# RWKV scan with a tile every six slots and exchanged chunk banks; S5 projection from x put in order by ScalarE

## The chip, the cores and the metric

The kernel runs on all eight cores of one Trainium2 chip, in one launch. The time is device microseconds of the slowest core, from its first to its last instruction with what little lies around it. The trace is one profiled execution, read on its slowest core.

## The reference

Two layers of a decoder run on a prompt of 1024 tokens (model width 1024) and on eight groups of four sample tokens, with shared weights. Layer 0 splits its width in two: an RWKV-7 time mixing of 8 heads x 64, and an S5 state space of 32 groups x 16 channels with 64 complex states each. Both take one input projection of the normalised x.

```python
def step(S, inp):                       # RWKV, per token and head
    r_t, w_t, k_t, v_t, kk_t, a_t = inp
    sa = jnp.einsum('bhvk,bhk->bhv', S, kk_t)
    S = (S * w_t[:, :, None, :]
         - sa[..., None] * (kk_t * a_t)[:, :, None, :]
         + v_t[..., None] * k_t[:, :, None, :])
    return S, jnp.einsum('bhvk,bhk->bhv', S, r_t)

z = h @ W['w_in_ab']                    # mixer input
za, u = z[..., :D_A_PROJ], z[..., D_A_PROJ:]   # u goes to S5
```

The output of the RWKV part is normalised per head and gated; S5 runs as a complex diagonal scan over u. Layer 1 is differential attention. An MLP follows each mixer, and a norm ends the whole. All is fp32.

## The kernel before

Every core computes layer 0 for the whole prompt and one sample group (1028 columns); layer 1 is divided by rows after its keys and values. The order of work is written by hand: one program per engine, and a semaphore step for each hand-over (`when` waits for a step, `sig` raises it). The change lies in two stretches of layer 0.

**The RWKV scan.** The 8 heads are 4 pairs (`N_PAIR`), a pair's 1024 tokens are 8 tiles of 128 tokens, so there are 32 tiles g. A tile is two chunks of 64 tokens. It passes 13 stages in 13 slots: `S_TM` (0, products of keys, two masks on VectorE), `S_D2`, `S_D4`, `S_D8`, `S_F` (1 to 4, an inverse by repeated squaring; stage 1 also transposes four operands to bank 4, and ScalarE copies them out as `tm_ready`), `S_L1`, `S_L2`, `S_M1`, `S_M2` (5 to 8, two block levels), `S_XY`, `S_ZQ` (9, 10), and `S_C0`, `S_C1` (11, 12), which apply chunk 0 and chunk 1 to the running state. In `S_L1` PE also forms a key-value product in bank 4, which ScalarE copies out as `rhs_ready`. Stages 0 to 10 of different tiles are independent; the state goes from chunk to chunk. Tile n starts in slot 7n (`TILE_LAG` = 7), so slots 0 to 5 of each seven hold a stage of two tiles, the seventh only stage 6 of one. `slots()` yields for each slot the tiles and what stands around them, and PE, VectorE and ScalarE go through the same list in the same order: first the stages, then `post` (normalisation and gate of a finished half pair, five steps and five later), `prep` (ten slots of preparation of the next half pair: cumulated decay, exponentials, norms), `few` (the 26 steps of the sample tokens, in the last pair), and fillings from `PLAN`: in pairs 0 to 2 the 72 projections of the next pair ("z", one matmul of 342 or 344 columns each, two records in the trace), then strips of the adaLN modulation (1 MB of weights each); in the last pair strips only, one every four slots. `fill_plan` spreads the projections over the slots of a pair up to 13 before its end.

Banks: tile g uses banks 2p and 2p+1 (b and c, p = g mod 2), and all tiles share bank 4 (a). Chunk 0 of the state step puts its products in bank a, chunk 1 in bank b. `rw_free` of g is raised when VectorE has read the output of chunk 1; `o_read` of g and chunk when it has read that chunk's.

**The S5 projection.** After the scan come 18 units (`u_unit`), two halves of 256 output columns each: one unit for the 4 sample tokens, eight for q = 0 to 7. Unit q takes as stationary operand every eighth token from q on, a step of 8 values in SBUF, and the weights as moving operand: 8 matmuls of 256 columns, 16 records. The first three stand in the post of the last half pair, the rest between strips and transposes for S5. VectorE meanwhile works out powers and rotations for S5 (`vector_s5`), starts them on `s5_turned`, and waits for the copy of the last unit before it goes on to the second powers, then makes the matrices for which PE's `left_y` waits.

## Time and profile before

| | us |
|---|---|
| median of 3 runs (2293.11 to 2464.59) | 2294.84 |
| the profiled execution | 2298.29 |
| its span, slowest of 8 cores (2262.6 to 2296.5) | 2296.5 |
| PE busy in the span | 2140.8 (93%) |
| VectorE busy | 1224.6 (53%) |
| ScalarE busy | 660.3 (29%) |
| the scan, from its first masks to its last post | 173 to 733 |
| the S5 projection | 733 to 824.5 |

PE is TensorE's matmuls, PEld its weight loads, DVE is VectorE, ACT is ScalarE. Busy times are unions of records; the end of a matmul is modelled and includes its way through the array. A row such as "x8" stands for eight records merged. L979 is the matmul helper, so all products have that line, and names tell them apart: `h_buffer,weight_ring` are the projections of the scan, `weight_ring,h_buffer` the S5 units, `msk` the masks. `<-DVE work` after a bracketed number means that the idle time ahead of the row was ended by a VectorE result.

### The profile page before, as it was taken

The numbers are of one execution on the slowest core, as the hardware profiler recorded it, in microseconds if no ns is written. First come the engines' busy times: TensorE is split into PE (matmuls) and PEld (weight loads), VectorE is DVE, ScalarE is ACT, GpSimd is POOL, SyncE is SP. The second block draws the span as 40 slices with busy tenths as digits, with TensorE's granted clock in tenths as the row PEclk, the third lists the DMA queues.
The fourth block names the chain that finished last, engine by engine and source line by source line (L and its number), as shares of the span: only waits on it lengthen the run. The fifth ranks groups of instructions, "written<-read, shape, count | busy, mean of one in ns | idle before, by whom it ended". The sixth has DMA issues, their size and how long they took to land.

```text
span 2296.5 us, 46218 instructions; the slowest of 8 cores (2262.6 to 2296.5 us)
## 1 busy us (share of the span) xinstructions
PE 2140.8 (93%) x20081; PEld 1838.8 (80%) x20081; DVE 1224.6 (53%) x2311; ACT 660.3 (29%) x1136; POOL 73.8 (3%) x133
## 2 busy tenths in 40 slices
PE   6999999898888998899999999999999899999997
PEld 4655565555555887698999999999999799878897
DVE  3226666666564889425544554455445883443412
ACT  4423333444333233413212111111111322433201
POOL 1000000000000300000000000000000000111000
PEclk8878999999778999899999999999999999999999
DMA  9310310303332320120111111111111122324695
GB/s 280 101 37 2 94 48 20 121 12 118 97 95 94 77 93 20 51 97 19 56 55 38 37 56 56 37 37 56 56 37 37 37 74 79 121 96 156 197 272 156
DMA packets 150381, 185.13 MB, mean 81 GB/s; under 512 B 4494, under 2 KB 139061, under 8 KB 149924
## 3 DMA queue, kind: packets, MB, share of 16 engines
q1 hardware_dynamic: 142712, 162.06, 23.0%
q0 software_dynamic: 6576, 19.48, 2.9%
q8 instruction: 158, 2.59, 0.5%
q10 hardware_dynamic: 892, 0.65, 0.1%
q14 instruction: 43, 0.35, 0.1%
HBM read 176.02 MB, written 6.14 MB: 79 GB/s over the span
## 4 chain that ended last, share of the span: by engine, by line
PE 73%; DVE 16%; issue 7%; ACT 3%; ACTq 1%; POOL 0%; DVEq 0%; POOLq 0%
PE banks L979 70%; DVE x_buffer L1980 3%; PE banks L983 3%; DVE work L1974 3%; DVE mix_buffer L1974 2%; DVE w_lo L1974 2%; DVE work L1980 1%; ACT work L2937 1%; DVE h_buffer L1980 1%; DVE work L1983 1%; ACTq L2950 0%; ACT L2937 0%; DVE mix_buffer L2850 0%; DVE mix_buffer L1980 0%; DVE h_buffer L1974 0%
## 5 line engine op out<-in xcount | busy, mean ns | idle before, releaser
L1980 DVE SCALAR_TENSOR_TENSOR x_buffer<-banks,modT,x_buffer 128x684 f32<-128x684 f32 (+2 forms) x408 | 234.5, 575 | 134.7 <-PE banks L979 123.1
L1974 DVE TENSOR_TENSOR work<-work 128x64 f32<-128x64 f32 (+7 forms) x208 | 110.7, 532 | 305.6 <-ACT work L2937 300.0
L979 PE MATMUL banks<-h_hi,w_hi 128*128 128x342 f32 (+1 forms) x1152 | 245.9, 321 | 6.9 <-DVE h_lo L1980 5.7
L979 PE MATMUL banks<-h_buffer,weight_ring 128*128 128x342 f32 (+1 forms) x672 | 251.5, 513 | 0.0
L979 PE MATMUL banks<-h_hi,w_lo 128*128 128x342 f32 (+1 forms) x1152 | 245.3, 320 | 0.0
L979 PE MATMUL banks<-h_lo,w_hi 128*128 128x342 f32 (+1 forms) x1152 | 245.1, 320 | 0.0
L979 PEld LDWEIGHTS banks<-work 64*64 64x64 f32 (+3 forms) x3838 | 134.7, 145 | 117.3 <-issue 42.6
L979 PE MATMUL banks<-work 64*64 64x64 f32 (+4 forms) x3838 | 191.9, 261 | 38.1 <-DVE work L1983 16.0
L979 PEld LDWEIGHTS banks<-h_hi,w_hi 128*128 128x128 f32 x1152 | 193.8, 189 | 10.4 <-issue 6.6
L979 PEld LDWEIGHTS banks<-h_hi,w_lo 128*128 128x128 f32 x1152 | 194.6, 189 | 0.0
L979 PEld LDWEIGHTS banks<-h_lo,w_hi 128*128 128x128 f32 x1152 | 193.9, 189 | 0.0
L979 PEld LDWEIGHTS banks<-h_buffer,weight_ring 128*128 128x128 f32 x672 | 132.7, 210 | 72.4 <-issue 17.7
L2937 ACT ACTIVATE work<-banks 128x256 f32<-128x256 f32 (+5 forms) x134 | 65.9, 492 | 426.6 <-PE banks L979 423.5
L979 PE MATMUL banks<-hidden_hi,w_hi 128*128 128x342 f32 (+1 forms) x768 | 164.6, 322 | 6.9 <-DVE x_buffer L1980 6.9
L2940 ACT CAST w_hi<-weight_ring 128x2048 fp32r<-128x2048 f32 (+1 forms) x56 | 86.3, 1541 | 271.1 <-PE banks L979 269.3
L979 PE MATMUL banks<-hidden_lo,w_hi 128*128 128x342 f32 (+1 forms) x768 | 163.6, 321 | 0.0
L979 PE MATMUL banks<-hidden_hi,w_lo 128*128 128x342 f32 (+1 forms) x768 | 162.8, 320 | 0.0
L979 PE MATMUL banks<-work,weight_ring 128*128 128x132 f32 x1280 | 148.6, 279 | 7.7 <-DMA weight_ring<-in_w_up 3.9
L979 PEld LDWEIGHTS banks<-work,weight_ring 128*128 128x128 f32 x1280 | 146.5, 192 | 9.9 <-DMA weight_ring<-in_w_up 5.0
L979 PEld LDWEIGHTS banks<-hidden_hi,w_hi 128*128 128x128 f32 x768 | 128.2, 189 | 11.5 <-DVE x_buffer L1980 11.3
L979 PEld LDWEIGHTS banks<-hidden_hi,w_lo 128*128 128x128 f32 x768 | 130.3, 189 | 0.0
L979 PEld LDWEIGHTS banks<-hidden_lo,w_hi 128*128 128x128 f32 x768 | 129.4, 188 | 0.0
(321 smaller groups left out, 3011.8 us busy)
## 6 DMA issues: line engine op xcount, KB each, us to landing
weight_ring<-in_w_ada SPq DMA_DIRECT2D x48, 1024.0 KB, 7.1
weight_ring<-in_w_up SPq DMA_DIRECT2D x32, 1024.0 KB, 5.6
weight_ring<-in_w_down SPq DMA_DIRECT2D x32, 1024.0 KB, 5.0
weight_ring<-in_diff_w_qkv SPq DMA_DIRECT2D x12, 1024.0 KB, 6.0
weight_ring<-in_w_out SPq DMA_DIRECT2D x8, 1024.0 KB, 6.6
weight_ring<-in_w_in_ab SPq DMA_DIRECT2D x12, 512.0 KB, 5.1
x_spill<-x_buffer SPq DMA_DIRECT2D x1, 4112.0 KB, 24.0
x_buffer<-x_spill SPq DMA_DIRECT2D x1, 4112.0 KB, 15.6
```

The lines of the kernel that those rows point to most:

```text
L979: return nc.tensor.matmul(out, lhsT, rhs, start=start, stop=stop)
L983: return nc.tensor.transpose(out, in_, m.ident[0:k, 0:k])
L1974: do(v.tensor_tensor(out, x, y, op), *steps)
L1980: do(v.scalar_tensor_tensor(out=out, in0=x, scalar=s, in1=y, op0=o1, op1=o2), *steps)
L1983: do(v.tensor_copy(out, x), *steps)
L2937: do(nc.scalar.activation(out, x, f, bias=bias, scale=scale, **kw), *steps)
L2940: do(nc.scalar.copy(out, x), *steps)
```

## The change

Tiles start every six slots. Slot 0 of each six then holds three stages (12, 6 and 0 of three tiles), the others two. Post and prep move with it. Chunk 0 takes bank b and chunk 1 bank 4. Stage 0 waits for the output of chunk 0 of tile g-2 to be read, and the transposes of stage 1 for that of chunk 1. The key-value product and its copy move from stage 5 to stage 3. Chunk 1 waits for `rhs_ready` of the next tile; chunk 0 no longer waits for `tm_ready` of the next.

For S5, ScalarE copies the eight tiles of the normalised x so that the tokens of one q stand side by side. It does so in 18 half copies (16 with a step of 8 values on the reading side, 2 plain) in the slots of `ORDER_AT`, 145 to 179, all in the last pair. Tile 0 goes to a free buffer (`spare`), each further tile to the place of the one before, and tile 0 from the free buffer to the last place; `u_unit` reads them in that order, q after q without a step, and the first unit waits for `h_ordered`.

```diff
-N_TILE, N_STAGE, TILE_LAG = TP // P, 13, 7
+N_TILE, N_STAGE, TILE_LAG = TP // P, 13, 6
-POST = dict(zip((7, 8, 9, 10, 11, 19, 20, 21, 22, 23),
+POST = dict(zip((7, 8, 9, 10, 11, 15, 16, 17, 18, 19),
+ORDER_AT = {(N_PAIR - 1) * TILE_LAG * N_TILE + TILE_LAG * (i // 3) + (1, 4, 5)[i % 3]: divmod(i, 2) for i in range(2 * KT + 2)}
...
-        old = (n - 1, i + TILE_LAG) if 0 < n <= N_ALL and i + TILE_LAG < N_STAGE else None
-        new = (n, i) if 0 <= n < N_ALL else None
+        tiles = [(n - back, i + TILE_LAG * back) for back in (2, 1, 0) if 0 <= n - back < N_ALL and i + TILE_LAG * back < N_STAGE]
...
+        self.spare = self.LWA[:, 0, 0, :]
...
+            if i == 0:
+                pe.wait_ge(*when("h_ordered", KT))
             if q < 8:
-                out, cols = banks[:, i % 4, 0:256], slice(q, TP, L8)
+                out, cols = banks[:, i % 4, 0:256], slice(q * P, q * P + P)
...
-                last = mm(out, m.hT[:, k, cols], m.wblock(n)[:, k, :], k == 0, k == KT - 1)
+                last = mm(out, m.hT[:, (k - 1) % KT, cols], m.wblock(n)[:, k, :], k == 0, k == KT - 1)
...
     if stage == S_TM:
         if g >= 2:
-            pe.wait_ge(*when("rw_free", g - 2))
+            pe.wait_ge(*when("o_read", g - 2, 0))
...
         if g:
             pe.wait_ge(*when("rhs_ready", g - 1))
+        if g >= 2:
+            pe.wait_ge(*when("rw_free", g - 2))
...
         across(1, one_and_power, power(FACTOR)).then_inc(*sig("pe", ("d8", g)))
+        pe.wait_ge(*when("tm_ready", g))
+        for h, ch in units:
+            cs = HALF[ch]
+            last = mm(cell(a, ch, h), m.G4[cs, p, h, A_KK, :], TM[cs, p, 2, HALF[h]])
+        last.then_inc(*sig("pe", ("kk_v", g)))
...
-        if stage == S_L1:
-            pe.wait_ge(*when("tm_ready", g))
-            if g:
-                pe.wait_ge(*when("o_read", g - 1, 0))
...
-        bank, k = (a, b)[ch], g % N_TILE
+        bank, k = (b, a)[ch], g % N_TILE
         if ch == 0:
             pe.wait_ge(*when("zt_ready", g))
             pe.wait_ge(*when("q_copied", g))
-            if g + 1 < N_ALL:
-                pe.wait_ge(*when("tm_ready", g + 1))
+        elif g + 1 < N_ALL:
+            pe.wait_ge(*when("rhs_ready", g + 1))
...
+        def order_h(i, half):
+            src, dst = (m.hT[:, i, :] if i < KT else m.spare), (m.hT[:, (i - 1) % KT, :] if i else m.spare)
+            if i == KT:
+                t = slice(half * HW, HW if not half else T)
+                cp(dst[:, t], src[:, t], *([("h_ordered", i)] if half else []))
+                return
+            js = slice(half * L8 // 2, (half + 1) * L8 // 2)
+            cp(dst[:, 0:TP].rearrange("p (j c) -> p j c", j=L8)[:, js, :],
+               src[:, 0:TP].rearrange("p (c j) -> p j c", j=L8)[:, js, :])
+            if half:
+                cp(dst[:, TP:T], src[:, TP:T], ("h_ordered", i))
...
+            if s in ORDER_AT:
+                order_h(*ORDER_AT[s])
...
-    elif stage == S_L1:
+    elif stage == S_D8:
         ac.wait_ge(*when("kk_v", g))
```

## Rows read from the trace of the kernel before

**Rows 1.** Five windows: window, us, busy per engine (count), clock, DMA share, GB/s
```profile
173.00:313.00 140.00, 129.11 (x2208) 81.67 (x2207) 91.60 (x237) 53.09 (x114) 0.00 (x0) 0.89 0.20 58
313.00:453.00 140.00, 127.82 (x2121) 81.01 (x2122) 92.27 (x234) 54.84 (x117) 0.00 (x0) 0.94 0.19 58
453.00:593.00 140.00, 126.48 (x2120) 80.87 (x2124) 92.28 (x234) 55.05 (x118) 3.23 (x6) 0.91 0.23 70
593.00:733.00 140.00, 110.47 (x2116) 79.17 (x2108) 84.12 (x239) 47.53 (x110) 0.72 (x1) 0.76 0.32 101
733.00:808.00 75.00, 75.00 (x371) 63.84 (x370) 55.35 (x162) 23.34 (x61) 19.54 (x34) 0.99 0.27 59
```

**Rows 2.** Waits of PE in the scan, 173:733: us in total, times, longest
```profile
PE banks L979 <- DVE work L1983: 16.0, 21, 1.7
PE banks L979 <- DVE work L1974: 14.7, 19, 2.2
```

**Rows 3.** Timeline of PE, pair 1: start, us, operation, count
```profile
329.04 0.34 PE L979 MATMUL banks<-work 64*64 64x64 f32 x8
329.31 1.42 PE L979 MATMUL banks<-h_buffer,weight_ring 128*128 128x344 f32 x4
330.66 0.34 PE L979 MATMUL banks<-msk,work 64*64 64x64 f32 x8
```

**Rows 4.** Timeline of PE, drain of the last tile; bracket: idle before and its end
```profile
721.98 0.34 PE L979 MATMUL banks<-work 64*64 64x64 f32 x8 [0.75 <-DVE work L1983]
...
722.93 0.34 PE L979 MATMUL banks<-msk,work 64*64 64x64 f32 x8
...
724.00 0.34 PE L979 MATMUL banks<-work 64*64 64x64 f32 x8 [0.61 <-DVE work L1983]
...
724.83 0.48 PE L979 MATMUL banks<-mix_buffer,work 64*64 64x128 f32 x2 [0.48 <-DVE work L1974]
```

**Rows 5.** VectorE by form, 313:453: count, busy us, mean ns, idle before
```profile
L1974 DVE TENSOR_TENSOR work<-banks,msk 128x512 f32<-128x512 f32 x8 | 5.5, 692 | 1.6 <-PE banks L979 0.6
...
L1974 DVE TENSOR_TENSOR mix_buffer<-banks,msk 128x384 f32<-128x384 f32 x8 | 4.5, 558 | 0.3
...
L1983 DVE COPY work<-banks 128x256 f32<-128x256 f32 x16 | 6.8, 424 | 10.8 <-PE banks L979 10.5
...
L1974 DVE TENSOR_TENSOR work<-work,banks 128x128 f32<-128x128 f32 x16 | 4.6, 288 | 9.8 <-PE banks L979 9.6
...
L1980 DVE SCALAR_TENSOR_TENSOR work<-banks,mix_buffer,work 128x64 f32<-128x64 f32 x15 | 4.3, 284 | 3.1 <-PE banks L979 2.8
...
L1974 DVE TENSOR_TENSOR mix_buffer<-banks,work 128x64 f32<-128x64 f32 x16 | 3.6, 224 | 0.6
...
L2512 DVE TENSOR_TENSOR_SCAN x_buffer<-mix_buffer,x_buffer 128x512 f32<-128x512 f32 x2 | 2.4, 1224 | 0.1
```

**Rows 6.** Timeline of PE's loads and products, first S5 units
```profile
734.87 2.46 PEld L979 LDWEIGHTS banks<-weight_ring,h_buffer 128*4 128x4 f32 x12 [0.25 <-issue]
...
738.30 4.09 PEld L979 LDWEIGHTS banks<-weight_ring,h_buffer 128*128 128x128 f32 x16 [0.24 <-issue]
...
738.73 3.96 PE L979 MATMUL banks<-weight_ring,h_buffer 128*128 128x256 f32 x16
```

**Rows 7.** Timeline of PE, a stream of contiguous loads, 2133 on
```profile
2133.29 14.64 PE L979 MATMUL banks<-work,weight_ring 128*128 128x132 f32 x128 [0.94 <-DVE work L1980]
```

**Rows 8.** Timeline of VectorE at the end of the S5 projection
```profile
825.19 0.07 DVE L2825 MEMSET h_buffer<- 64x8 f32 x1 [2.71 <-ACT x_buffer L2940]
...
831.05 3.03 DVE L1980 SCALAR_TENSOR_TENSOR h_buffer<-ident,work,banks 128x128 f32<-128x128 f32 x8
```

**Rows 9.** The window 757:822.5, columns as in rows 1
```profile
757.00:822.50 65.50, 65.50 (x445) 57.56 (x443) 59.98 (x142) 16.40 (x53) 13.68 (x26) 0.96 0.21 58
```

**Rows 10.** ScalarE by form, 593:733, SBUF to SBUF
```profile
L2937 ACT ACTIVATE x_buffer<-x_buffer 128x512 f32<-128x512 f32 x7 | 4.4, 631 | 0.2
```

**Rows 11.** Timeline of PE, stage 1 behind the masks
```profile
699.03 0.34 PE L979 MATMUL banks<-mix_buffer,work 64*64 64x64 f32 x8 [1.37 <-DVE mix_buffer L1974]
```

More of the change, by code:

```diff
@@ L421, in slots @@
         step = s - SAMPLE_FIRST if 0 <= s - SAMPLE_FIRST < SAMPLE_STEPS else None
-        yield s, old, new, prep, post, step
+        yield s, tiles, prep, post, step
 def fill_plan():
@@ L1249, in u_unit @@
             for k in range(KT):
-                last = mm(out, m.hT[:, k, cols], m.wblock(n)[:, k, :], k == 0, k == KT - 1)
+                last = mm(out, m.hT[:, (k - 1) % KT, cols], m.wblock(n)[:, k, :], k == 0, k == KT - 1)
             last.then_inc(*sig("pe", ("u_done", i), *([("weights_used", n)] if i % U_HALF == U_HALF - 1 else [])))
-        for s, old, new, prep, post, step in slots():
+        for s, tiles, prep, post, step in slots():
             if s == 1 - PREP_LEAD:
                 free_banks()
-            for tile in (old, new):
-                if tile:
-                    tensor_rwkv_stage(pe, led, m, mm, tr, *tile)
+            for tile in tiles:
+                tensor_rwkv_stage(pe, led, m, mm, tr, *tile)
             tensor_rwkv_around(pe, led, m, mm, prep, post)
@@ L1503, in tensor_rwkv_stage @@
         across(1, lambda xs, y: m.G3[xs, p, y, 1 + lv, :], power(FACTOR)).then_inc(*sig("pe", ("level_p1", g, lv)))
-        if stage == S_L1:
-            pe.wait_ge(*when("tm_ready", g))
-            if g:
-                pe.wait_ge(*when("o_read", g - 1, 0))
-            for h, ch in units:
-                cs = HALF[ch]
-                last = mm(cell(a, ch, h), m.G4[cs, p, h, A_KK, :], TM[cs, p, 2, HALF[h]])
-            last.then_inc(*sig("pe", ("kk_v", g)))
     elif stage in (S_L2, S_M2):
@@ L2170, in _ @@
         late = ()
-        for s, old, new, prep, post, step in slots():
-            for tile in (old, new):
-                if tile:
-                    vector_rwkv_stage(led, m, V_, *tile)
+        for s, tiles, prep, post, step in slots():
+            for tile in tiles:
+                vector_rwkv_stage(led, m, V_, *tile)
             if post:
@@ L2481, in vector_rwkv_stage @@
         ch = stage - S_C0
-        q, bank = 2 * k + ch, (a, b)[ch]
+        q, bank = 2 * k + ch, (b, a)[ch]
         Q, _, D = (m.QTD[:, 2 * p + ch, i, :] for i in range(3))
@@ L3150, in _ @@
         late = ()
-        for s, old, new, prep, post, step in slots():
-            for tile in (old, new):
-                if tile:
-                    scalar_rwkv_stage(ac, led, m, act, cp, *tile)
+        def order_h(i, half):
[9 more added lines that the diff above has]
+                cp(dst[:, TP:T], src[:, TP:T], ("h_ordered", i))
+        for s, tiles, prep, post, step in slots():
+            for tile in tiles:
+                scalar_rwkv_stage(ac, led, m, act, cp, *tile)
             fill(late)
```

2 lines of the change are left out of this document (1 added, 1 removed).

## The prediction, made before the change was run

> **What bounds the kernel now.** Five windows of the slowest core come first [rows 1]: one for each of the four head pairs of the scan, 140 us of 56 slots each, so 2.5 us a slot, and one for the S5 input projection. The reader should compare PE's busy column with the length of the window. The first three pairs keep PE busy for 129.1, 127.8 and 126.5 of 140 us, the last for 110.5. PE's idle time is thus 10.9 + 12.2 + 13.5 = 36.6 us in 168 slots (0.22 us a slot) and 29.5 us in the 56 of the last pair (0.53). VectorE is busy for 84 to 92 us, ScalarE for 48 to 55. The list of waits then says what ended PE's idle time in the scan [rows 2]: VectorE's results; its copies and its plain tensor operations alone stand for 16.0 + 14.7 = 30.7 of the 66.1 us, in 40 short stalls. The scan is therefore bound by PE's own stream in pairs 0 to 2 (the next pair's projections alone are 144 records at 1.42 / 4 us [rows 3], 51 us a pair), with stops for VectorE's answers between slots, and by the round trip PE, VectorE, PE in pair 3, which has no projections to fill with and whose granted clock is 0.76 against 0.89 to 0.94. In the fifth window PE is busy for all of its 75 us.
>
> About 2.0 us of 2298.3 us lie outside the span of 2296.5. The three runs have their median at 2294.84, 3.5 us under the profiled execution. I take the sum off both alike.
>
> **Part 1: a tile every six slots.** The 13 stages of a tile stay, their instructions stay, and so do the projections (now over 35 slots of a pair instead of 43), strips, prep and post. Only the number of slots falls, 7 x 32 = 224 to 192, before a tail of 16 as now. So no busy time goes; what can go is what a slot costs beyond its work. The slot that vanishes is the seventh, where only stage 6 of one tile runs. Two places show its price. Inside pair 1 it begins at 329.03 and the next one at 330.66, 1.63 us, in which the projections take 1.42 us to the end of their last record [rows 3]. Moved elsewhere they take about as long again, so it frees 0.2 us; up to 0.5 if four records append in 4 x 0.29 us. Add what PE idles per slot there, 0.22 us. That gives 0.2 to 0.7, and I choose 0.4, since VectorE has to do the same work in fewer slots. For 24 tiles: 24 x 0.4 = 9.6 us (bounds 5 and 17). In pair 3, without projections, the drain of the last tile shows the price of a slot that holds one tile: starts at 721.98, 722.92, 724.00 and 724.83, so 0.94, 1.08 and 0.83 us [rows 4]. Mean 0.95; 8 x 0.95 = 7.6 us (bounds 8 x 0.3, if stage 6 lengthens the slot it moves to by PE's 0.34 and VectorE's 0.29, and 8 x 2.5 = 20, if a whole slot of today's length goes).
>
> What becomes heavier is slot 0 of each six: stage 12 of tile n-2, stage 6 of n-1 and stage 0 of n. VectorE prepares the state while PE forms its product, then does 0.28 + 0.22 behind it, 0.29 for stage 6 and the two masks, 0.69 + 0.56 [rows 5]: with the preparation some 2.5 us, against 0.42 + 1.25 = 1.7 now. In every 24 slots one of these also has the 1.22 us scan of prep [rows 5]. PE needs the masks only for stage 1 of n, which stands behind its projections and stage 7; 72 projections in 35 slots put 2 x 2 records or 1.2 to 1.4 us there beside PE's tile work, so the 2.5 us just fit in pairs 0 to 2 and lack, as an estimate, 0.5 us in pair 3, while slot 4 gives up a state update for the two shorter additions of stage 10. The ten slots of prep become fuller by 0.24 tile, some 1.9 us of VectorE work each half pair; its stalls there are why I stay at 0.4 and not 0.7.
>
> **Part 2: exchanged banks and moved waits.** Chunk 0 goes to bank b, chunk 1 to bank 4. Stage 0 of g+2 then waits for the read of chunk 0, one slot back, not for chunk 1, which is in its own slot. Without this, a lag of six would put VectorE's chunk 1 read between stage 12 and stage 0 in one slot. The key-value product moves from stage 5 to stage 3, so bank 4 is free by slot 5. Each new wait has its producer two or three slots back (tm_ready, rhs_ready) or first in VectorE's slot before. Stage 1's transposes now wait for the chunk 1 output of two tiles ago; behind them on PE stand that slot's projections, and behind those everything. But they stand behind gram_masked, which VectorE gives later than that read. Cost 0; bounds 0 and, if that read is late by its own 0.22 us [rows 5] in each tile, 7 us. The products and copies of the key-value step are the same in number and size. On SyncE nothing moves; the strips' loads of 1 MB come every four slots, 8.8 us apart for 10, with DMA busy for 0.32 of the last pair [rows 1].
>
> **Part 3: ordered x for S5.** Today each q takes the stationary operand in steps of 8 values. Its 16 weight loads take 4.09 us in all, start to start about 0.25, and 16 products of 256 columns 3.96 us [rows 6]: the loads set the pace, 0.244 us apiece. The unit with a four-column stationary operand runs 12 loads in 2.46 us, 0.205 each [rows 6]; there the products of 256 columns set the pace. A contiguous 128-column load costs at most 14.64 / 128 = 0.114 us in a stream [rows 7], under the products. So a full unit should fall from 16 x 0.245 to 16 x 0.21, by 0.55 us at most; 16 units, 8.8 us, and I take 0.45 each, 7 us. Not all of it reaches the end. VectorE finishes its rotations 2.71 us before the last projection is copied, at 825.19 - 2.71 = 822.5, and everything after, up to the matrices that left_y waits for at 831.05 + 3.03 = 834.1, is its own work [rows 8]. From 757 to 822.5 it is busy for 60.0 of 65.5 us [rows 9], so PE's gain can't pull it forward much. Two full units lie ahead of s5_turned, on which VectorE's work starts, and give it 0.9 us. Part 3 is worth 0.9 + 2.7 = 3.6 us (bounds 2 and 9).
>
> This hides 18 half copies on ScalarE in slots 145 to 179, in pair 3. A copy of 128x512 from SBUF to SBUF takes 0.63 us there [rows 10]; with steps of 8 on the reading side, double is my bound, from the factor of two of the weight loads. So 11 to 23 us more on an engine busy for 47.5 of 140 [rows 1], behind the slot's own stage items, in slots 1, 4 and 5, after which no ScalarE stage item is due (slots 0, 2) or the next is a slot away. The first projection waits for the last copy, some 20 slots earlier. Cost 0; if that cover is gone, 18 x 0.63 = 11 us.
>
> The Trainium skill (SBUF — State Buffer, Door 1: The DMA port swizzle) says that SBUF has 16-byte cachelines and that each access that crosses to a new line pays; a step of 8 fp32 is 32 bytes. The weight loads agree (0.244 against 0.114). The same rule speaks against the change: it charges ScalarE's copies, which would be the 23 us end of the term above, still hidden in 140 us.
>
> **Part 4: the clock.** It is 0.94 in pair 1, 0.76 in pair 3, the pair in which PE idles most [rows 1]. The same work in less time leaves fewer gaps. If pair 3 came to 0.94, its 110.5 us of PE time would shrink by 110.5 x (1 - 0.76 / 0.94) = 21 us at most, so the bounds are 0 and 21. A tile in six slots thins the gaps by a seventh: I take 2.
>
> Sum: 9.6 + 7.6 + 3.6 + 2 = 22.8, say 23 us. 2298.3 - 23 = 2275; from the median, 2294.8 - 23 = 2272.
>
> **Rivals.** (A) The slot is the unit of cost: 32 slots x 2.5 us = 80 us, 2215. For it: VectorE and ScalarE have room. Against: PE is busy for 127 of 140 in three of four pairs, and none of that goes. A half-way form is likelier, in which the clock stays up and the stops of 0.22 and 0.53 us in today's slots close too: 24 x 1.1 + 8 x 2.2 + 7 = 51 us, 2244. Chance 0.08 for the whole, 0.17 for half of the way. (B) Slower: slot 0 with three tiles. If the masks of stage 0, now last of three on VectorE, arrive late, PE stalls at stage 1 in each of 32 tiles. It decides from 0.6 us a tile, what the vanished slot pays on average; at 1.5 us a tile the scan grows by 32 x 0.9 = 29 us less 4 for S5, 2320. For it: stage 1's stall behind the same masks, 1.37 us at 699.0 [rows 11]. Against: only pair 3 lacks filling. Chance 0.08. (C) The scan gives nothing, since PE's stream and prep bound it, and only S5's 3.6 us are left: 2291. Chance 0.17. (D) ScalarE's copies sit in the way of state copies in pair 3 and eat 11 us: 2283, 0.08. A reordered x that is waited for at the first projection would show there too. My forecast: 0.42.
>
> **How the numbers follow.** Likeliest 2272. Range 2238 to 2300: it takes in C, D and the half-way form of A, and leaves out the far end of A and B. Two per cent, what a measurement of this kernel can tell from no change, is 46 us, under 2249: reached by A (0.08) and by most of the half-way form (0.14 of 0.17). Slower by as much is over 2341, the worse half of B. Faster 0.22, same 0.74, slower 0.04.
>
> **What would show it.** Distance between the first masks of tiles 8 apart: 140 us now; 135 to 137 right, 120 is A, over 140 is B. PE's idle time per pair under 12 us. A full S5 unit of 16 products at 3.4 to 3.5 us, and VectorE's idle time of 2.7 us before its memset gone, with PE now waiting for VectorE before left_y. What makes the forecast wrong is above all the number 0.4: a per-slot cost that the trace shows only as a remainder.

## The result and the profile after

The changed kernel takes 2290.73 us (median of 20 runs), the kernel before 2298.76 us in the same comparison (20 runs). The ratio is 0.9969, interval 0.9958 to 0.9981, so 7 us are gained (4.4 to 9.7). The forecast was 23. The direction was right and the size three times too large. It is a difference that a spread of 2% would hide; only many runs side by side show it. Ratio and interval take only executions in the faster of two states that every version of this kernel falls into; in the slower one it takes some per cent longer.

First, windows of the kernel after on its slowest core, cut where [rows 1] are cut by stage: four head pairs (from the first masks of a pair's first tile to those of the next pair's; the last from tile 24 to tile 31), the drain from the last tile's masks to the first S5 unit, and the S5 units. Columns as in [rows 1].

```profile
165.25:288.70 123.45, 112.12 (x1983) 72.59 (x1982) 84.09 (x213) 50.42 (x106) 0.00 (x0) 0.91 0.24 64
288.70:425.17 136.47, 123.52 (x2121) 79.97 (x2120) 92.28 (x234) 56.03 (x117) 0.00 (x0) 0.96 0.21 60
425.17:561.96 136.79, 122.75 (x2133) 79.56 (x2132) 92.29 (x235) 56.04 (x117) 3.23 (x6) 0.96 0.22 65
561.96:683.90 121.94, 97.90 (x1954) 70.06 (x1954) 79.97 (x226) 65.00 (x125) 0.72 (x1) 0.78 0.32 94
683.90:709.50 25.60, 20.59 (x367) 13.98 (x366) 11.23 (x36) 5.88 (x18) 0.00 (x0) 0.70 0.42 127
709.50:794.60 85.10, 85.10 (x552) 65.39 (x552) 65.69 (x171) 26.23 (x72) 19.54 (x34) 0.94 0.24 59
```

Pairs 1 and 2 take 136.5 and 136.8 us, inside the forecast's 135 to 137. PE's idle time in them, the length less its busy column, is 13.0 and 14.0 us, not under 12: it did not fall. What fell is PE's busy time (127.8 and 126.5 before, 123.5 and 122.8 now), though its instructions are the same. The granted clock beside it rose from 0.94 and 0.91 to 0.96. A higher clock shortens busy time for the same work; whether it is the whole of it is looked at below.

All later tables are means over the eight cores of one profiled execution, in us. "Scan" is the first masks to the last, "drain" the last masks to the first S5 unit, "S5" the first unit to the first GLU product.

| kernel | scan | pair 0 | pair 1 | pair 2 | tiles 24 to 31 | drain | S5 |
|---|---|---|---|---|---|---|---|
| before | 531.8 | 125.5 | 138.6 | 139.2 | 128.6 | 22.5 | 201.5 |
| before again (b_again) | 529.2 | 122.8 | 138.9 | 140.1 | 127.3 | 21.8 | 201.5 |
| after | 517.9 | 122.1 | 137.0 | 136.8 | 122.0 | 25.6 | 199.7 |
| after again (r_after) | 518.9 | 120.7 | 138.0 | 136.6 | 123.7 | 25.1 | 201.6 |

Scan -12, drain +3, S5 -1 make 10 us by these two executions of each, a little over the timed 4.4 to 9.7; with more executions it is 8 (see below). From the GLU product to the end after's first execution is longer by 11 us than before's, its second by nothing: that stretch differs between executions, not between kernels.

### The profile page after: what moved, and what is told of

Same layout as the page of the kernel before. It is cut to its first block, busy times and chain, and to the rows that moved or that the text cites. A ratio compares the mean times of both kernels' runs of the same rounds, so it can differ in the third digit from the quotient of the medians.

```text
span 2288.3 us, 46246 instructions; the slowest of 8 cores (2262.9 to 2288.3 us)
## 1 busy us (share of the span) xinstructions
PE 2134.8 (93%) x20081; PEld 1840.1 (80%) x20081; DVE 1224.8 (54%) x2311; ACT 683.7 (30%) x1164; POOL 73.8 (3%) x133
## 4 chain that ended last, share of the span: by engine, by line
PE 67%; DVE 20%; issue 7%; ACT 3%; ACTq 1%; DMA 0%; POOL 0%; DVEq 0%; POOLq 0%
PE banks L980 65%; DVE work L1975 4%; DVE mix_buffer L1975 3%; DVE x_buffer L1981 3%; PE banks L984 3%; DVE w_lo L1975 2%; DVE work L1981 2%; DVE work L1984 1%; DVE h_buffer L1981 1%; ACT work L2937 1%; ACT L2937 1%; DVE x_buffer L1975 1%; DVE work L1978 1%; ACTq L2950 0%; DVE x_buffer L1978 0%
## 5 line engine op out<-in xcount | busy, mean ns | idle before, releaser
L980 PE MATMUL banks<-h_buffer,weight_ring 128*128 128x342 f32 (+1 forms) x672 | 230.4, 480 | 0.3 <-issue 0.3
L980 PEld LDWEIGHTS banks<-work 64*64 64x64 f32 (+4 forms) x3838 | 122.2, 141 | 95.5 <-issue 43.0
L980 PE MATMUL banks<-work 64*64 64x64 f32 (+5 forms) x3838 | 173.4, 254 | 25.5 <-DVE work L1975 11.9
L980 PEld LDWEIGHTS banks<-h_buffer,weight_ring 128*128 128x128 f32 x672 | 124.5, 196 | 67.8 <-issue 15.1
L980 PE MATMUL banks<-work,weight_ring 128*128 128x132 f32 x1280 | 158.9, 291 | 3.7 <-ACT mix_buffer L2940 1.4
L980 PEld LDWEIGHTS banks<-work,weight_ring 128*128 128x128 f32 x1280 | 157.5, 204 | 5.1 <-ACT mix_buffer L2940 1.7
L980 PEld LDWEIGHTS banks<-hidden_hi,w_hi 128*128 128x128 f32 x768 | 128.6, 189 | 11.5 <-DVE x_buffer L1981 11.3
```

The source lines that it names most:

```text
L980: return nc.tensor.matmul(out, lhsT, rhs, start=start, stop=stop)
```

## The experiments

**One part at a time.** Four kernels: after unaltered, and each part alone.

> The changed kernel once more, unaltered, for a second trace. Two theories of where the forecast gain of 23 us went. Clock theory: the two stretches after the changed code that were longer in the first trace, from the GLU products to the first MLP product (+5 us in the mean of the cores) and the last stretch of own rows (+4.4 us), were longer by the clock of that one execution; then here they are at their lengths of before (162.5 and 355.3 us) and the span is 2270 to 2276. Sizes theory: the scan and S5 give only 8 us in all whatever the clock does later; then the time is again 0.3% below before and the scan from first to last masks is 518 us again.

> The kernel before, a tile every seven slots, with only x put in order by ScalarE for the S5 products. VectorE-cap theory: PE's 16 full units go from 3.96 to about 3.5 us (-6 to -8 us in the projection), but PE then waits for VectorE and the stretch from the last unit to the GLU products grows by 3 to 4 us: net -2 to -4 us, ratio 0.9983 to 0.9990. Rival, copies in the way: ScalarE's 18 copies lengthen the last pair by 5 us or more and the net is zero or slower. Rival, full gain: -7 us, 0.997.

```
before, with Part 3 of the change only:
+ORDER_AT = {...}
...
-                out, cols = banks[:, i % 4, 0:256], slice(q, TP, L8)
+                out, cols = banks[:, i % 4, 0:256], slice(q * P, q * P + P)
```

> The changed kernel without the ordering of x: the units take every eighth token again. If the parts add up and the forecast's sizes hold: -19 us (0.9915). Sizes from the comparison of the two traces: -11 us (scan -14, drain +3), 0.995. If the copies cost time in the last pair, its 7 tiles here take less than the 122.0 us of the changed kernel.

```
after, without Part 3:
-ORDER_AT = {...}
...
-                out, cols = banks[:, i % 4, 0:256], slice(q * P, q * P + P)
+                out, cols = banks[:, i % 4, 0:256], slice(q, TP, L8)
...
```

> A tile every seven slots with only the exchanged banks, the moved waits and the key-value product in stage 3. Forecast: 0 to +7 us, 0. If the new waits cost something by themselves, a pair takes more than 138.6 us here; if they are free, 138 to 139 and a ratio of 1.000 +- 0.001.

```
the kernel just above, with
-N_TILE, N_STAGE, TILE_LAG = TP // P, 13, 6
+N_TILE, N_STAGE, TILE_LAG = TP // P, 13, 7
-POST = dict(zip((7, 8, 9, 10, 11, 15, 16, 17, 18, 19),
+POST = dict(zip((7, 8, 9, 10, 11, 19, 20, 21, 22, 23),
```

| kernel | ratio to before | scan | pair 0 | pair 1 | pair 2 | tiles 24 to 31 | drain | S5 |
|---|---|---|---|---|---|---|---|---|
| r_after | 0.9973 [0.9932, 1.0014] | 518.9 | 120.7 | 138.0 | 136.6 | 123.7 | 25.1 | 201.6 |
| e_order_only | 0.9988 [0.9952, 1.0023] | 528.1 | 121.7 | 139.2 | 139.8 | 127.3 | 22.0 | 200.6 |
| e_lag6_only | 0.9990 [0.9951, 1.0029] | 517.8 | 121.0 | 137.4 | 136.6 | 122.8 | 25.4 | 202.0 |
| e_banks_only | 1.0001 [0.9959, 1.0043] | 536.3 | 124.1 | 142.4 | 140.2 | 129.6 | 22.0 | 201.3 |

The timed ratios can't separate parts of 1 to 4 us: their intervals are twice that wide. The lengths of the stages can. Three things stand out: the longer drain comes with the lag; the ordering of x is worth about 1 us, not 3.6; and the exchange of banks, for which the forecast took zero, makes the scan longer.

**Is the exchange's cost real, and which half of it?**

> The kernel before, unaltered, profiled again, so that its stages can be held against those of the part kernels in one state of the chip. If the bank exchange is neutral, the stretch from the first masks to the last (531.8 us in the first profile of before, mean of the cores) comes out near the 536 of the kernel that has the exchange alone; if the exchange costs the 4 us that it seems to, it comes out at 530 to 532. Drain from the last masks to the first S5 unit 22 to 22.5 us in either case; ratio 1.000 +- 0.003.

> The kernel before (a tile every seven slots) with one half of the exchange: kk_v and ScalarE's copy of it moved from stage 5 to stage 3, without the wait for the output's reader, and the first state chunk waiting for rhs_ready of the next tile instead of tm_ready; the banks of the two chunks as before. Theory (the moved kk_v puts work and a wait for ScalarE into the slots that are already full): first to last masks 534 to 537 us, as in the kernel with both halves (536.3), against 528.1 to 531.8 without. Rival (the swapped banks cost it): 528 to 532. Third: the 6.6 us were the spread of single executions, then either kernel reads 528 to 532.

```
 before:
     elif stage == S_D8:
...
+        pe.wait_ge(*when("tm_ready", g))
+        for h, ch in units:
+            cs = HALF[ch]
+            last = mm(cell(a, ch, h), m.G4[cs, p, h, A_KK, :], TM[cs, p, 2, HALF[h]])
+        last.then_inc(*sig("pe", ("kk_v", g)))
-        if stage == S_L1:
...
-                pe.wait_ge(*when("tm_ready", g + 1))
+                pe.wait_ge(*when("rhs_ready", g + 1))
-    elif stage == S_L1:
+    elif stage == S_D8:
         ac.wait_ge(*when("kk_v", g))
```

> The kernel with the exchanged banks and a lag of 7 once more, unaltered. Real cost of the exchange: first to last masks 534 to 538 us again, with pairs 1 and 2 either near 134.5 (full clock) or near 144.9 (clock falls twice), as in the first reading. Spread only: 528 to 532.

Measured scans: 529.2 for b_again, 535.7 for the early kk_v alone, 534.0 for the exchange again. So three readings with the early kk_v have 534.0 to 536.3, three without it at the same lag 528.1 to 531.8: means 535.3 and 529.7, 5.6 us. Of these, 2.2 lie in pair 0, which swings most from core to core of one execution (120.5 to 128.3 us in before); beyond pair 0 the three without it take 406.3, 406.3 and 406.4 us and the three with it 407.9 to 412.1. The moved product, with its copy and its waits, carries the cost; the swapped banks add nothing that can be seen.

PE's idle time in the scan separates the kernels more sharply than the lengths do (us, means over eight cores and the executions of each row, range of the executions in brackets; "at half clock" is twice what the granted clock lacks of 1, times the length):

| | scan | PE busy | PE idle | at half clock |
|---|---|---|---|---|
| lag 7, kk_v in stage 5 (before, b_again, e_order_only) | 529.7 | 468.0 | 61.7 (60.9 to 62.4) | 106.1 |
| lag 7, kk_v in stage 3 (e_banks_only, n_banks_again, n_kkv_only) | 535.3 | 469.7 | 65.7 (65.2 to 66.0) | 111.6 |
| lag 6, kk_v in stage 3 (eight executions) | 519.4 | 458.0 | 61.4 (61.1 to 61.8) | 98.6 |

So 4.0 of the 5.6 us are waits of PE. They grow ahead of the 64x64 products that read `work` (28.0 to 28.6 us without, 31.3 to 32.2 with) and ahead of those that read `work` and `bd` (4.8 to 5.2, then 6.5 to 6.8). Most end with results of VectorE; in n_kkv_only 11.2 us of the first kind end with ScalarE's copy for `rhs_ready`, which chunk 0 waits for there.

With one timed run each (2287.04 and 2280.54 against 2279.8 for before) these two say nothing about the whole.

Held against the kernel with the same banks, the lag alone then takes the scan from 535.3 to 519.4 (mean of the eight executions with lag 6 and the scan as in after: 517.8 to 521.1; they include kernels that are described below), which is 15.9 us for 31 slots, 0.51 each. The forecast had 17.2.

**Where does a slot's price come from?** These are pair 1 of the exchanged-bank kernel at lag 7 on two cores of one execution (core 1, then core 0), of before (b_again, core 0) and of after (r_after, core 1), each a window with the columns of [rows 1]:

```profile
281.99:416.42 134.43, 120.94 (x2129) 77.61 (x2128) 92.31 (x234) 54.76 (x116) 0.00 (x0) 1.00 0.20 60
```
```profile
280.80:425.73 144.93, 133.12 (x2120) 84.85 (x2116) 92.28 (x235) 54.70 (x116) 0.00 (x0) 0.89 0.19 60
```
```profile
277.98:417.58 139.60, 128.71 (x2129) 82.53 (x2128) 92.29 (x234) 54.70 (x116) 0.00 (x0) 0.93 0.21 59
```
```profile
277.20:413.74 136.54, 124.66 (x2121) 80.21 (x2120) 92.26 (x235) 56.03 (x117) 0.00 (x0) 0.95 0.19 60
```

The same pair with the same instructions takes 134.4 us on one core and 144.9 on another, and the clock column tells them apart: 1.00 and 0.89. Pairs 1 and 2 of all cores give 96 readings at lag 7 (the six executions of the first two rows of the table). A line through length against time at half clock rises by 0.33 us per us and meets full clock at 133.8 us; the eight readings with under 3 us at half clock, all from kernels with the early kk_v, are 134.4 to 135.1 us long. At lag 6, eight executions give 128 readings, and the shortest is 135.4 us, with 3.4 us at half clock. So near full clock no gain of six slots over seven is seen in these two pairs, but only two of the readings at lag 6 lie under 10 us of half clock. What the lag saved there is in part time at 1.2 GHz: 19 us of a pair with exchanged banks at lag 7, 13 at lag 6. By the line that is 2 of the 3.8 us that such a pair became shorter.

It is not all, and least of all in pair 0. These are b_again, core 3, and r_after, core 1, both with 17.1 us of pair 0 at half clock:

```profile
155.06:280.78 125.72, 113.83 (x2008) 72.04 (x2008) 85.33 (x217) 50.38 (x106) 0.00 (x0) 0.93 0.23 65
```
```profile
155.57:277.20 121.63, 110.31 (x1982) 71.56 (x1982) 84.10 (x213) 50.43 (x106) 0.00 (x0) 0.93 0.22 67
```

The clock is the same and the pair 4.1 us shorter. Part of that is work that left the window: 26 records fewer, four of them projections, 1.4 us by [rows 3]. Pairs 1 and 2 have the same work at both lags. There, with one slope for both, the readings at lag 6 lie 1.8 us a pair below those of the three executions with the early kk_v at lag 7 (in pair 1, at 13 to 15 us of half clock, 139.3 us for three readings and 136.5 to 136.6 for 21). In pair 0 it is 4.1 and in tiles 24 to 31 4.3 us, where one to two strips of 1.7 us (176 strip products of PE for 197 to 208) have gone to the drain. So of the 15.9 us, 4 are clock, some 5 are work that moved out of the windows, and some 7 are the slots at equal clock, 0.2 us each. These shares are estimates by straight lines and record counts.

Where the clock falls, it falls behind a stop. The first rows show r_after, core 1: PE waits 2.64 us for VectorE, which has small operations of the fill ahead of stage 6's subtraction, and 0.85 for the masks. The windows behind it are the same core:

```profile
376.57 0.34 PE L980 MATMUL banks<-msk,work 64*64 64x64 f32 x8 [2.64 <-DVE work L1975]
377.89 0.34 PE L980 MATMUL banks<-mix_buffer,work 64*64 64x64 f32 x8 [0.85 <-DVE mix_buffer L1975]
```
```profile
374.00:377.00 3.00, 0.42 (x16) 0.32 (x16) 2.69 (x10) 0.94 (x2) 0.00 (x0) 1.00 1.05 334
377.00:380.00 3.00, 2.15 (x34) 1.53 (x31) 2.86 (x5) 0.78 (x2) 0.00 (x0) 0.81 0.64 223
380.00:384.00 4.00, 3.87 (x59) 2.33 (x60) 1.78 (x5) 3.25 (x6) 0.00 (x0) 0.72 0.00 1
```

PE busy for 0.42 of 3 us at clock 1.00, and only then 0.81 and 0.72: the stop itself costs 2.6 us, the work behind it runs slow as well. In before, such stretches lie in a pair's fourth tile and in its seventh and eighth; in after only in the last two.

Three kernels test this.

> The kernel after without the ordering of x and with a tile every EIGHT slots (the exchanged banks kept): 8 slots more a pair than the kernel with exchanged banks and a lag of 7, 16 more than after. Theory: outside the halved clock the slots cost nothing in pairs 0 to 2, because TensorE's 121 us of work and its 13 us of waits for VectorE's preparation are the same: pairs 1 and 2 again 133.5 to 135 us plus 0.3 us for each us at half clock. Rival (0.3 to 0.4 us a slot, as forecast): 2.4 to 3.2 us a pair over that line. Pair 3, where tiles are bound by the chain of waits, 7 to 9 us longer than at a lag of 7 in both; drain no longer.

```
e_lag6_only, with
-N_TILE, N_STAGE, TILE_LAG = TP // P, 13, 6
+N_TILE, N_STAGE, TILE_LAG = TP // P, 13, 8
-POST = dict(zip((7, 8, 9, 10, 11, 15, 16, 17, 18, 19),
+POST = dict(zip((7, 8, 9, 10, 11, 23, 24, 25, 26, 27),
```

Ratio 1.0280 [1.0216, 1.0344], scan 600.7 us: 65 above lag 7. Pairs 1 and 2 take 151.7 and 153.9 us, with 31 and 36 us at half clock. The theory's line (134.5 + 0.3 x 31 to 36) would give 144 and 145: it fails by 8 and 9 us, so slots have a price beside the clock's. From 8 to 7, slots are worth 11 and 13 us a pair, more than the forecast's 3.2; from 7 to 6, 3.6 and 4.1 (140.8 and 140.7 to 137.2 and 136.6). A slot's price is not one number, it falls as the slots fill.

> The kernel after with TensorE kept busy ahead of its idle times by products 128x128 whose results nobody reads: 6 ahead of the strips in the 36th and 42nd slot of pairs 0 to 2, 8 ahead of each strip of pair 3, 22 between the y powers and left_y in S5. Theory (the granted clock, not the number of slots, sets the length of a pair: over 72 core readings of the kernels so far a pair's length is 133.5 to 134.5 us plus 0.3 us for each us at half clock, at a lag of 6 and of 7 alike): pairs 1 and 2 fall from 137.4 and 136.6 to 134.5 to 135.5; pair 3 by 2 to 8; from the first S5 unit to the GLU product 201.6 falls to 199.5; in all -6 to -12 us against after. Rival (slots set the length, the clock only follows the idle time): pairs 1 and 2 stay or grow by up to the 2.7 us of the added products, time the same or slower.

> The kernel before with the same kind of products: 6 ahead of the strips in the 50th and 54th slot of pairs 0 to 2 and 8 ahead of each strip of pair 3 (nothing in S5). Theory (clock): pairs 1 and 2 fall from 138.9 and 139.7 to 135 to 137 (one of the two falls of the clock in a pair, in its fourth tile, is not reached by these products), so that the advantage of a lag of 6 in pairs 1 and 2 (2.3 us a pair) all but goes. Rival (slots are worth 0.3 to 0.4 us each): pairs 1 and 2 at 139 or above, and 2.5 to 3.2 us a pair above the kernel with the products and a lag of 6.

```
+                    stay_awake(8 if x in ada_batch(N_PAIR - 1) else awake, bank)
                     strip_sums(x, bank)
...
-            fill(PLAN.get(s, ()))
+            fill(PLAN.get(s, ()), 6 if s in AWAKE_AT else 0)
... k_awake only, in S5:
     turn_y(0)
+    pe.wait_ge(*when("ut_copied", 0))
+    stay_awake(22, 0)
     left_y(0)
```

Both were slower: 1.0211 [1.0134, 1.0288] and 1.0069 [1.0019, 1.0119]. The products ahead of pair 3's strips were a mistake of mine: that part of the scan went from 123 to 140.5 us in k_awake, from 128 to 147.5 in b_awake. PE is what pair 3 waits for at those points, though it idles 24 us of it. In pairs 1 and 2, k_awake has 137.1 and 136.1 (after, mean of eight: 137.2 and 136.6), b_awake 137.2 and 139.6 (before: 138.9 and 139.7). b_awake's pair 1 is the best test of the clock's price: its time at half clock fell from 17.4 to 5.7 us, by the line worth 3.9, and the pair became 1.7 us shorter with up to 2.7 us of added products in it. Three windows of k_awake, core 0, show why so little came: tiles 14 and 15 of pair 1, then tiles 24 to 31.

```profile
379.00:398.56 19.56, 15.32 (x306) 10.48 (x306) 13.85 (x31) 12.59 (x24) 0.00 (x0) 1.00 0.64 188
398.56:415.73 17.17, 14.29 (x258) 11.14 (x259) 11.77 (x29) 4.50 (x14) 0.00 (x0) 0.68 0.40 125
552.32:688.63 136.31, 113.10 (x2134) 88.99 (x2138) 79.97 (x226) 65.07 (x125) 0.72 (x1) 0.87 0.26 80
```

In tile 14 the clock stayed at 1.00 and the tile took 19.6 us (21.2 in r_after, core 1, at 0.86). The next tile then ran at 0.68 and took 17.2 instead of 15.3. The fall was moved, not removed. The causal step from idle time to clock to tile length is thus shown for one tile; that the whole pair would reach 134.5 us is not. Idle time alone does not decide it either: of the two cores of one execution above, the one at full clock idled more (13.5 us) than the one at 0.89 (11.8).

**Is early kk_v still a cost at lag 6?**

> The kernel after with kk_v and ScalarE's copy of it back in stage 5 (banks still exchanged, x still ordered, lag 6). Theory (the early kk_v costs 5.4 us a scan, at a lag of 6 too): first to last masks 513 to 516 us instead of the 519.1 of six readings of the lag of 6; time 4 us below after. Rival 1 (at a lag of 6 its place does not matter, as the slots are full anyhow): 518 to 520. Rival 2 (put back, it makes the second state chunk, now one slot behind it, wait for ScalarE's copy on the path of the state): 521 to 526.

```
 after:
-    [kk_v in stage S_D8]
+    [the same five lines in stage S_L1]
-    elif stage == S_D8:
+    elif stage == S_L1:
         ac.wait_ge(*when("kk_v", g))
```

Scan 523.9 us, and 527.1 in the second kernel that has this edit (q_best, below): 4 to 8 above after, where the theory wanted 513 to 516. Rival 2 is the nearest, and its wait is there: some ten waits of PE a core in the scan, 9.4 us, end with the copy that raises `rhs_ready`, which stands behind activations of prep on ScalarE. After has none. One of them, q_best, core 2:

```profile
401.12 0.63 ACT L2940 ACTIVATE x_buffer<-x_buffer 128x512 f32<-128x512 f32 x1
401.78 0.27 ACT L2943 COPY mix_buffer<-banks 128x128 f32<-128x128 f32 x1
...
402.07 0.30 ACT L2943 COPY mix_buffer<-mix_buffer 128x128 f32<-128x128 f32 x1
...
402.42 0.78 PE L980 MATMUL banks<-work 64*64 64x64 f32 x15 [1.71 <-ACT mix_buffer L2943]
```

But they take the place of others: PE's waits that VectorE's `x_buffer` ends fall from 10.1 to 2.2 us, and PE idles 60.3 and 61.0 us in the scan, no more than in after. What is longer is the time at half clock, 116 and 122 us against 94 to 103. The size is uncertain as well. S5, which the edit does not touch, took 207.4 us in q_kkv_l1's execution, 50 of them at half clock; of its 4.5 us in the scan 3.6 lie in pair 0, and beyond pair 0 it takes 397.9 us where the eight take 395.3 to 398.3. q_best takes 402.1 there. So the cost of Part 2 can't be had back by undoing it; whether the late product costs 1 or 5 us at a lag of 6 is open. (The ratio of q_kkv_l1, 0.9948 [0.9904, 0.9993], does not show this; its interval is wider than the effect.)

**The drain.**

> The kernel after, with the last pair's modulation strips one every three slots instead of one every four, so that the last ends before the drain, as most did before the change. Theory: the drain's 3.1 us (25.1 to 25.6 instead of 22.0 to 22.5 from the last masks to the first S5 unit) are the strips that lag 6 pushed behind the last tile. Then the drain comes back to 22 to 22.5 and the time falls by 1 to 3 us against after (the scan's last tiles take on part of the strips' work). Rival: the drain is longer because three tiles are in flight at its start instead of two, whatever else is in the slots; then it stays at 25 and the time does not move.

```
-        s = period * (N_PAIR - 1) + 4 * i + 1
+        s = period * (N_PAIR - 1) + 3 * i + 1
```

On cores 0 and 1 of this execution the drain is 20.9 and 21.9 us against 25.1 in r_after: its growth was the strips. (Its seven timed runs, 2289.5 to 2496.6 us, are too far apart to compare.) But tiles 24 to 31 take 133.0 and 132.8 us, 9 more than in r_after, and a wait shows that had not been there. Waits of PE in this stretch, f_strips3 and then r_after, both core 1 (us in all, times, longest):

```profile
PE banks L980 <- ACT modT L2937: 11.0, 9, 1.9
PE banks L980 <- DVE mix_buffer L1975: 5.2, 7, 0.9
```
```profile
PE banks L980 <- DVE work L1975: 12.2, 12, 1.9
PE banks L980 <- DVE mix_buffer L1975: 6.5, 9, 1.0
```

A strip's bank has to be read by ScalarE before the next strip may write it. Every three slots, PE waits for that read 9 times, 11 us. At four slots it does not, but 14 strips then need 53 slots and a pair at lag 6 has 48. PE's strip products after the last tile's masks, r_after core 1 (masks at 672.95) and b_again core 1 (688.20):

```profile
677.74 1.07 PE L980 MATMUL banks<-weight_ring,condT 128*32 128x256 f32 x16
684.49 1.93 PE L980 MATMUL banks<-weight_ring,condT 128*32 128x256 f32 x16
692.39 1.94 PE L980 MATMUL banks<-weight_ring,condT 128*32 128x256 f32 x16
697.73 0.85 PE L980 MATMUL banks<-strip_pick,modulation_rows 128*128 128x2 f32 x4
```
```profile
696.19 1.07 PE L979 MATMUL banks<-weight_ring,condT 128*32 128x256 f32 x16
```

Three strips in the drain instead of one, two of them at 1.2 GHz, and the last strip's turn directly ahead of the first S5 unit.

**The copies that order x.**

> The kernel after without ScalarE's ordering copies and without TensorE's wait for them; the S5 products read the same contiguous 128 columns of x, which is then not in order, so they multiply the wrong tokens (the amount of work is unchanged). Tells what the 18 copies of 128x512 in the last pair cost. Theory: nothing, since ScalarE waits in that pair for longer than they last: pair 3 and drain within 0.5 us of after (123.6 and 25.2). Rival (they stand in the way of ScalarE's copies for TensorE): pair 3 shorter by 1 to 3 us. S5 as in after in both cases.

```
after:
-        def order_h(i, half): ...
-            if i == 0:
-                pe.wait_ge(*when("h_ordered", KT))
```

This kernel leaves the ordering out, so its S5 products multiply the wrong tokens; only its time is of use. Ratio 0.9958 [0.9909, 1.0008]; tiles 24 to 31 123.6 us (after, mean of eight: 123.1), drain 25.3, S5 201.3, scan 521.1. The copies cost nothing, as forecast. A copy with steps of 8 takes 1.13 us, one without 0.62 and an activation of the same size 0.63 (r_after, ScalarE by form, tiles 24 to 31: count, busy us, mean ns, idle before):

```profile
L2940 ACT COPY h_buffer<-h_buffer 128x512 f32<-128x512 f32 x14 | 15.9, 1132 | 0.4
L2937 ACT ACTIVATE x_buffer<-x_buffer 128x512 f32<-128x512 f32 x7 | 4.4, 630 | 0.2
...
L2940 ACT COPY h_buffer<-x_buffer 128x512 f32<-128x512 f32 x1 | 0.6, 618 | 0.0
```

**Where S5's gain went.** PE's loads and products of a full unit, r_after core 1, answering [rows 6]:

```profile
703.60 3.21 PEld L980 LDWEIGHTS banks<-weight_ring,h_buffer 128*128 128x128 f32 x15 [0.24 <-issue]
```
```profile
703.60 3.62 PE L980 MATMUL banks<-weight_ring,h_buffer 128*128 128x256 f32 x16
```

3.62 us for 3.96; from first unit to last the kernel before takes 90.2 us (mean of two executions) and after 84.6 and 83.5: some 6 of the 7 us of PE's own time arrived. VectorE (three lines: memset, additions, the two products that read left_y and left) and PE (left_y and left), r_after core 1, answering [rows 8]:

```profile
787.01 0.07 DVE L2825 MEMSET h_buffer<- 64x8 f32 x1
...
792.87 3.03 DVE L1981 SCALAR_TENSOR_TENSOR h_buffer<-ident,work,banks 128x128 f32<-128x128 f32 x8
...
799.95 1.23 DVE L1975 TENSOR_TENSOR mix_buffer<-banks,work 128x1024 f32<-128x1024 f32 x1 [0.42 <-PE banks L980]
802.90 1.23 DVE L1975 TENSOR_TENSOR mix_buffer<-banks,work 128x1024 f32<-128x1024 f32 x1 [1.73 <-PE banks L980]
```
```profile
796.04 3.80 PE L980 MATMUL banks<-h_buffer,mix_buffer 128*128 128x130 f32 x16 [5.30 <-DVE h_buffer L1981]
799.64 3.16 PE L980 MATMUL banks<-h_buffer 128*128 128x130 f32 x16
```
```profile
792.00:796.00 4.00, 0.00 (x0) 0.00 (x0) 3.61 (x12) 0.04 (x1) 0.00 (x0) 0.91 0.94 302
796.00:802.00 6.00, 5.96 (x27) 5.99 (x28) 4.66 (x5) 0.00 (x0) 0.00 (x0) 0.50 0.08 30
```

The 2.71 us ahead of the memset are gone. But PE, early now, idles 5.30 us (1.56 in before), its clock falls, left_y and left run at 0.50, 1.2 GHz, and last 3.8 + 3.2 us instead of about 2 each, and VectorE, which had not waited for them, now waits 0.42 + 1.73. Of 3 us saved 2 go back there, and on the same core 0.8 more at the last quarter (VectorE waits 3.17 us there, 2.35 in before).

> The kernel after, with VectorE adding the diagonal to the first S5 matrices (8 operations, 3.0 us) ahead of the memset and the powers for the next quarter (0.8 + 4.4 us) instead of behind them. Theory: VectorE's saved 2.7 us were given back because TensorE, now ahead, idles 5.3 us before left_y for these additions, its granted clock falls to 0.50 to 0.69 and left_y and left take 3.8 + 3.2 us instead of 2.0 + 2.0, so that VectorE waits 0.4 + 1.7 us for them. With the additions first, TensorE's wait is under 1 us, left_y and left take 2 us each at 2.4 GHz and VectorE's two waits are gone: -2 to -3 us against after, all between the last S5 unit and the first GLU product. Rival: TensorE's clock stays down for another reason (its work there is small), left_y still takes 3.8 us, and as VectorE's own work is the same the gain is under 1 us.

```
+    made(0)
     do(v.memset(m.CAp[1][:, :, 0:7, :], 0.0))
     output_powers(1)
-    made(0)
```

S5 202.0 us, no gain; ratio 1.0011 [0.9957, 1.0066]. left_y and left are back at 2 us each, but PE's idle time only moves: 4.8 us ahead of the strip behind them, whose 16 products then take 1.93 instead of 1.07 and the next matrices 3.50 instead of 1.93, for which VectorE waits 1.8 us.

> The kernel after, with 36 products 128x128 on a free bank (their results are not read) between the turning of the y powers and left_y, so that TensorE is busy while VectorE gets ready. Theory (the clock falls because TensorE idles 5.3 us): granted clock 1.00 through left_y, left_y and left 2.0 us each instead of 3.8 + 3.2, VectorE's waits of 0.4 + 1.7 us gone, -2 to -3 us against after. Rival (the idle time only shows that TensorE is early; the clock falls anyhow or does not matter): left_y 3.8 us as in after, 0 us; if the 36 products last longer than the wait, +1 us.

S5 201.2 us, ratio 0.9991 [0.9942, 1.0040]. The clock stayed up (left_y 1.96, left 1.95), but the 36 products (72 records, 0.115 us each) lasted 8.3 us for an idle time of 5.3 and made VectorE wait 1.45 + 0.57. With 22 (and, in k_awake, other products elsewhere) S5 was 199.3. Alone:

> The kernel after with 22 products 128x128 on a free bank ahead of left_y and nothing else: the version that should beat both kernels. Theory: TensorE's clock stays at 1.00, left_y and left take 2 us each, VectorE's waits of 0.4 and 1.7 us are gone: from the first S5 unit to the GLU product 199.2 us instead of 201.6, scan and drain as in after, time 2 us less than after, 9 less than before. Rival (the 2.4 us seen with more products elsewhere came from those): 201 to 202 us.

Its S5 is 198.5 us. The same place on core 1:

```profile
796.59 5.18 PE L980 MATMUL banks<-ident,mean 128*128 128x128 f32 x44
801.86 2.03 PE L980 MATMUL banks<-h_buffer,mix_buffer 128*128 128x130 f32 x16
803.73 1.95 PE L980 MATMUL banks<-h_buffer 128*128 128x130 f32 x16
```
```profile
805.39 2.48 DVE L1977 TENSOR_TENSOR mix_buffer<-banks,work 128x1024 f32<-128x1024 f32 x2
```

VectorE runs both its products without a wait. Against r_after 3.1 us of 201.6 are back, by work whose results nobody reads. Against after's first execution (199.7) it is 1.2: there the clock over the 6 us from left_y's start was 0.51 on two cores and 0.72 to 0.76 on the other six. Two timed runs (2288.1 and 2354.9) say nothing beside that; the next two kernels have twelve each:

> The kernel after with the 22 products ahead of left_y, now timed. S5 from the first unit to the GLU product 198.5 us in its first reading, 201.6 in that of after: expected 198 to 200 again, and a time 9 to 10 us below before (0.9955 to 0.9965) where after is at 0.9969. Rival: the 3 us are given back by a lower clock later, then 0.997 as after.

> Both edits: kk_v back in stage 5 and the 22 products ahead of left_y. If both theories hold, 8 us below after and 14 to 15 below before (0.9935); if only the S5 part does, 9 to 10 below before; if kk_v's place costs (rival 2 of the first run), the same as before or slower.

m_s5awake_t: S5 198.3 us, scan 519.5, ratio 0.9966 [0.9923, 1.0008]. q_best: S5 198.0, scan 527.1, ratio 0.9970 [0.9932, 1.0009]. By its stages the kernel after with 22 products ahead of left_y is the best of all, 1 to 3 us under after; by the clock on the wall that is within the interval, and not shown.

## Why the prediction was wrong, step by step

- **Part 1, the lag: right in sum.** Forecast 9.6 + 7.6 = 17.2 us; against the kernel with the same banks 15.9. The 0.4 us a slot in pairs 0 to 2 measured (125.1 + 140.8 + 140.7 - 122.4 - 137.2 - 136.6) / 24 = 0.43, and tiles 24 to 31 gave 5.5 (128.6 to 123.1) where the pair had been put at 7.6. But that sum is partly luck. At equal clock a slot of pairs 1 and 2 is worth 1.8 / 8 = 0.2 us, half of the forecast's 0.4, and PE's idle time, which made half of that, did not shrink against before (61.7 us of the scan, then 61.4). The rest of the 15.9 is 4 us of clock, for which the forecast had a term of its own, and some 5 us of work that only left the scan, strips above all, which the drain pays.
- **Part 2, the exchange: the step that failed most.** "Cost 0; bounds 0 and 7." It cost 5.6 us at the old lag, 4.0 of them as waits of PE, near the upper bound of 7. The prediction looked for a late signal at the transposes, and priced the move of kk_v at nothing because products and copies are the same in number and size. What the move costs is its place.
- **The drain: a term that was missing.** +3.1 us. The forecast kept "a tail of 16 as now" and named the strips' four slots only for their loads; 14 x 4 slots don't fit into 48.
- **Part 3, S5: sized 3.6, measured 0.8.** The unit came a little short (3.62 against 3.4 to 3.5), VectorE's 2.7 us came as said, and so did PE's new wait before left_y. That this wait would halve PE's clock, and hand 2 to 3 us back, was not followed.
- **Part 3's copies: right**, 0 us. The strided copy takes 1.8 times the plain one, so the copies came near the 23 us end, and that was hidden as well. The Trainium skill (SBUF — State Buffer, Door 1: The DMA port swizzle) says that each access that crosses to a new line of 16 bytes pays a penalty; the trace agrees by direction: 1.13 against 0.62 us.
- **Part 4, the clock: 2 us as a term of its own.** The 13 us less at half clock in the scan are worth some 4 us by the line, against the kernels with the same place of kk_v. They are inside the 15.9 us above and can't be added to them.

Sum: -15.9 + 5.6 + 3.1 - 0.8 = -8.0 us of mean stage lengths, beside 7 timed. Rival C (2291) comes nearest to the time, but by luck. It has the scan give nothing and S5 give 3.6 us; the scan gave 10.3 (15.9 less 5.6), the drain took 3.1 back, and S5 gave 0.8. And 2291 is counted from a median of 2294.8, where before measured 2298.76 in the comparison. B did not come: masks 8 tiles apart are nearer, not further. A did not come at this lag; from 8 to 7 a slot is worth 1.4 to 1.6 us.

The Trainium skill (TensorE: Matmul & The Clock Gate, HAM oscillation — how this bites in real kernels) says that a wait of PE can throttle it and that the work behind then starts slow, and prices slow time at one half of itself. The first part this trace shows (5.30 us idle, then 0.50). The price in a scan pair is 0.33, not 0.5: over the readings of pairs 1 and 2, PE's busy time grows by 0.40 for each us at half clock and its idle time shrinks by 0.08.

Open: which hand-over makes PE wait 4.0 us more with the early kk_v at lag 7, as the waits end with results that are waited for in before as well; and why the late one at lag 6 goes with more time at half clock (119 us for 98.6) and no more waits. What a slot costs at equal clock is seen as a remainder only. And lengths at full clock rest on eight readings at lag 7 and on none at lag 6.

## What to carry to other kernels

When a step makes TensorE early for another engine's result, ask what it does while it waits: here an idle time of 5.3 us was followed by work at 1.2 GHz, and where that work is on the other engine's path, the gain comes back as its wait. Filling such a wait with products of the right length (5.2 us for 5.3, not 8.3) kept 1 to 3 us of the stage here; filler where TensorE is waited for cost 17 to 20. And a stage that became shorter has to be read at equal clock and equal work: of the 15.9 us that the scan lost, a quarter was clock and a third was work that had moved out of it. And when slots are taken away, count what is spaced in slots: strips every four slots slid into the drain, and wider or denser spacing had each its price.

## What was not expected of the hardware

- The same pair of the same kernel in the same execution takes 134.4 us on one core and 144.9 on another, with the same program and VectorE busy for 92.3 us in both; what differs is the time at the lower clock (1.1 and 32.4 us). Stage lengths of a single core of a single run can mislead by 10 us here.
- A fall of the clock can be moved: kept at 1.00 in one tile (19.6 us for 21.2), TensorE fell to 0.68 in the next (17.2 for 15.3).
